# First attention of a two-layer trunk: transposes of the probabilities moved from pair p-1 to pair p-2

## What was changed

A second pair of probability buffers is added, chosen by the parity of the pair. The transposes, their copies, the value products and the writing of the result of pair p-2 (not p-1) now stand in step p; the loops of ScalarE and VectorE get one step more. On TensorE step 7 has four pieces of the output projection in place of seven, and the pieces behind it are dealt out anew. The two transposes of pairs 5, 6 and 7 follow each other directly.

```diff
--- before.py
+++ after.py
@@ -209,6 +209,8 @@
         sm = sb("sm", [P, 2, 6, TT])
         work = sb("work", [P, 8 * S + 3 * (CHUNK + S) + 3 * S])
 
+        p_odd = sb("p_odd", [P, 2, S])
+
         def view(at, *shape):
             size = int(np.prod(shape))
             v = work[:, at:at + size]
@@ -223,7 +225,7 @@
         raw_a, qt_a, va = view(0, 2, S), view(3 * S, 2, S), view(5 * S, NC, P)
         swapped = [m_q, r_kv]
         kpad, vpad = view(PAD, 2, CHUNK + S), view(PAD + 2 * (CHUNK + S), CHUNK + S)
-        p_a = [view(7 * S, S), view(PAD + 3 * (CHUNK + S), S)]
+        p_a = [[view(7 * S, S), view(PAD + 3 * (CHUNK + S), S)], [p_odd[:, 0, :], p_odd[:, 1, :]]]
         pt_a = view(PAD + 3 * (CHUNK + S) + S, 2, S)
 
         P_AT = [P * i * (i + 1) // 2 for i in range(TT)]
@@ -667,10 +669,10 @@
             for e in range(2):
                 last = a.activation(kpad[e * HD:(e + 1) * HD, 1, CHUNK:CHUNK + S], qt_a[HD:P, 0, :], ACT.Copy)
             last.then_inc(k_late, 1)
-            for p in range(PAIRS + 1):
-                if p > 0:
+            for p in range(PAIRS + 2):
+                if p > 1:
                     for e in range(2):
-                        act.wait_ge(t_full, 2 * (p - 1) + e + 1)
+                        act.wait_ge(t_full, 2 * (p - 2) + e + 1)
                         a.activation(pt_a[:, e, :], TA[e][:, :], ACT.Copy).then_inc(pt_done, 1)
                         if e == 0 and p + 1 < PAIRS:
                             raw(2 + p)
@@ -683,13 +685,13 @@
                     for e in range(2):
                         act.wait_ge(mx_ready, 2 * p + e + 1)
                         for i in range(TT):
-                            a.activation(p_a[e][:, i * P:(i + 1) * P], SC[e][:, i * P:(i + 1) * P], ACT.Exp,
+                            a.activation(p_a[p % 2][e][:, i * P:(i + 1) * P], SC[e][:, i * P:(i + 1) * P], ACT.Exp,
                                          bias=sm[:, e, 1, i:i + 1], scale=SCALE_A,
                                          accum_out=sm[:, e, 3, i:i + 1])
                         a.activation(sm[:, e, 2, :], sm[:, e, 1, :], ACT.Exp,
                                      bias=sink[:, 2 * p + e:2 * p + e + 1]).then_inc(exp_done, 1)
-                if p > 0:
-                    head_pair_out(p - 1)
+                if p > 1:
+                    head_pair_out(p - 2)
             n = square(n + 2 + PAIRS, G_FFN2)
             n = ffn(n, G_FFN1 + KD)
             n = ffn(n, G_MIX + KD)
@@ -1006,13 +1008,13 @@
                         dve.wait_ge(exp_done, 2 * p + e + 1)
                         step_done(v.tensor_tensor(sm[:, e, 4, :], sm[:, e, 3, :], sm[:, e, 2, :], ALU.add))
                         step_done(v.reciprocal(sm[:, e, 5, :], sm[:, e, 4, :]))
-                        pe3 = p_a[e].rearrange("p (i k) -> p i k", i=TT)
+                        pe3 = p_a[p % 2][e].rearrange("p (i k) -> p i k", i=TT)
                         v.tensor_tensor(pe3, pe3, sm[:, e, 5, :].unsqueeze(2).to_broadcast([P, TT, P]),
                                         ALU.mult).then_inc(p_ready, 1)
                 if p + 1 < PAIRS:
                     low(n + 3 + p + AHEAD)
-                if p > 0:
-                    pair_out(p - 1)
+                if p > 1:
+                    pair_out(p - 2)
             n = square(n + 2 + PAIRS, 1.0, G_FFN2, late=1)
             n = ffn(n, M_A, G_FFN1 + KD)
             n = ffn(n, M_A + 2, G_MIX + KD)
@@ -1318,7 +1320,7 @@
                     else:
                         pe.wait_ge(pt_done, 2 * (p - 1) + e + 1)
                     for i in range(TT):
-                        last = t.transpose(TA[e][:, i * P:(i + 1) * P], p_a[e][:, i * P:(i + 1) * P], ident)
+                        last = t.transpose(TA[e][:, i * P:(i + 1) * P], p_a[p % 2][e][:, i * P:(i + 1) * P], ident)
                     last.then_inc(t_full, 1)
 
             def scores_a(p):
@@ -1359,27 +1361,27 @@
 
             out_a = n + 2 + PAIRS
             for p in range(PAIRS):
-                if p == 0:
-                    normed(n, 3)
+                if p < 2:
+                    normed(n, 3 + p)
                 elif p + 1 < PAIRS:
-                    normed(n, 3 + p, lambda: transposes_a(p - 1, (0,)), 7)
-                    transposes_a(p - 1, (1,))
+                    normed(n, 3 + p, lambda: transposes_a(p - 2, (0,)), 7)
+                    transposes_a(p - 2, (1,))
                 else:
-                    out_part(out_a, 0, 0, 5)
-                    out_part(out_a + 1, 0, 0, 2)
-                    transposes_a(p - 1, (0,))
-                    transposes_a(p - 1, (1,))
+                    out_part(out_a, 0, 0, 4)
+                    transposes_a(p - 2)
                 scores_a(p)
-                if p > 0:
-                    outputs_a(p - 1)
-
+                if p > 1:
+                    outputs_a(p - 2)
+
+            out_part(out_a, 0, 4, 5)
+            out_part(out_a + 1, 0, 0, 5)
+            transposes_a(PAIRS - 2)
+            outputs_a(PAIRS - 2)
             out_part(out_a, 0, 5, 6)
-            out_part(out_a + 1, 0, 2, 6)
-            transposes_a(PAIRS - 1, (0,))
-            out_part(out_a + 2, 0, 0, 4)
-            transposes_a(PAIRS - 1, (1,))
+            out_part(out_a + 1, 0, 5, 6)
+            out_part(out_a + 2, 0, 0, 6)
+            transposes_a(PAIRS - 1)
             outputs_a(PAIRS - 1)
-            out_part(out_a + 2, 0, 4, 6)
             for c in (6, 7):
                 for j in range(3):
                     out_part(out_a + j, 0, c, c + 1)
```

## The computation

```python
q, k = apply_rope(q, cos, sin), apply_rope(k, cos, sin)
kb, vb = band(k), band(v)                        # own and preceding chunk of 64
logits = einsum('bnqhgd,bnkhd->bnhgqk', qc, kb) * (64 ** -0.5)
logits = where(valid, logits, -inf)
probs = softmax(concatenate([logits, sink], -1))[..., :-1]
out = einsum('bnhgqk,bnkhd->bnqhgd', probs, vb)
x = x + out.reshape(b, s, 1024) @ w_out
```

## Baseline

| what | value |
| --- | --- |
| time, median of 3 runs | 1811.55 us (1810.66 to 1811.99) |
| the profiled execution: time, span | 1812.13 us, 1810.3 us |
| TensorE matmul busy | 1789.5 us (99%) |
| VectorE busy | 919.2 us (51%) |
| ScalarE busy | 621.3 us (34%) |
| TensorE's share of the chain that ended last | 92% |

### Profiler output for the unedited kernel

The page is one execution under the profiler, slowest core; times in us unless marked ns, Lnnn a source line. Parts: engine busy times, 40 slices in busy tenths (PEclk is TensorE's granted clock), DMA queues, the critical chain, the costliest instruction groups (busy, mean ns, idle before and its releaser), DMA issues.

```text
span 1810.3 us, 23131 instructions
## 1 busy us (share of the span) xinstructions
PE 1789.5 (99%) x8521; PEld 1464.2 (81%) x8521; DVE 919.2 (51%) x1392; ACT 621.3 (34%) x1054; POOL 141.7 (8%) x120
## 2 busy tenths in 40 slices
PE   8999999999999999999999999999999999999998
PEld 6888888887788888888888888888766788888887
DVE  5543443468654434445543343456798544344375
ACT  5322222346543222223332231233465443122222
POOL 0100100011011001010110010100000011010010
PEclk9999999999999999999999999999999999999999
DMA  6433333233233333323333333334112333333321
GB/s 174 124 94 93 102 95 90 85 108 90 77 105 103 94 93 102 95 87 95 106 95 99 95 97 97 90 89 123 28 38 64 91 95 107 102 93 104 93 94 58
DMA packets 316402, 170.50 MB, mean 94 GB/s; under 512 B 13297, under 2 KB 311470, under 8 KB 316334
## 3 DMA queue, kind: packets, MB, share of 16 engines
q1 hardware_dynamic: 315168, 167.60, 32.0%
q10 hardware_dynamic: 1166, 2.01, 0.4%
HBM read 163.03 MB, written 2.10 MB: 91 GB/s over the span
## 4 chain that ended last, share of the span: by engine, by line
PE 92%; DVE 4%; issue 1%; ACT 1%; DMA 1%; SPq 0%; POOL 0%; DVEq 0%; POOLq 0%; ACTq 0%
PE bank L1183 29%; PE bank L1185 28%; PE bank L1184 28%; PE bank L1440 1%; PE bank L1464 1%; PE bank L1452 1%; DMA w_raw<-ffn_gu 0%; ACT w_hi L563 0%; PE bank L1321 0%; DVE w_lo L788 0%; PE bank L1351 0%; PE bank L1197 0%; PE bank L1336 0%; DMA r_kv<-work 0%; DVE sm L1085 0%
## 5 line engine op out<-in xcount | busy, mean ns | idle before, releaser
L1183 PE MATMUL bank<-h_hi,w_hi 128*128 128x512 f32 x1520 | 594.2, 391 | 0.2 <-DVE h_lo L816 0.2
L1185 PE MATMUL bank<-h_hi,w_lo 128*128 128x512 f32 x1520 | 591.7, 389 | 0.0
L1184 PE MATMUL bank<-h_lo,w_hi 128*128 128x512 f32 x1520 | 591.5, 389 | 0.0
L788 DVE TENSOR_TENSOR w_lo<-w_raw,w_hi 128x1024 fp32r<-128x1024 f32 (+2 forms) x316 | 391.3, 1239 | 309.9 <-ACT w_hi L563 301.3
L563 ACT ACTIVATE w_hi<-w_raw 128x1024 fp32r<-128x1024 f32 (+2 forms) x316 | 316.8, 1003 | 288.3 <-PE bank L1185 271.1
L1183 PEld LDWEIGHTS bank<-h_hi,w_hi 128*128 128x128 f32 x1520 | 285.4, 188 | 59.9 <-DVE h_lo L816 0.6
L1185 PEld LDWEIGHTS bank<-h_hi,w_lo 128*128 128x128 f32 x1520 | 285.3, 188 | 59.7
L1184 PEld LDWEIGHTS bank<-h_lo,w_hi 128*128 128x128 f32 x1520 | 285.4, 188 | 58.3
L1183 PE MATMUL bank<-y_hi,w_hi 128*128 128x512 f32 x784 | 306.2, 391 | 0.7 <-DVE w_lo L788 0.7
L1185 PE MATMUL bank<-y_hi,w_lo 128*128 128x512 f32 x784 | 305.1, 389 | 0.0
L1184 PE MATMUL bank<-y_lo,w_hi 128*128 128x512 f32 x784 | 305.1, 389 | 0.0
(11 more groups left out here) (161 smaller groups left out, 1056.4 us busy)
## 6 DMA issues: line engine op xcount, KB each, us to landing
w_raw<-ffn_gu SPq DMA_DIRECT2D x176, 512.0 KB, 3.8
w_raw<-ffn_d SPq DMA_DIRECT2D x70, 512.0 KB, 3.9
w_raw<-ffn_d SPq DMA_DIRECT2D x24, 384.0 KB, 3.3
w_raw<-a_in SPq DMA_DIRECT2D x10, 512.0 KB, 3.9
w_raw<-a_out SPq DMA_DIRECT2D x8, 512.0 KB, 4.3
w_raw<-b_out SPq DMA_DIRECT2D x8, 512.0 KB, 3.7
w_raw<-b_in SPq DMA_DIRECT2D x5, 512.0 KB, 3.9
w_raw<-b_qup SPq DMA_DIRECT2D x16, 144.0 KB, 2.3
```

The costliest lines, as they stand in the source:

```text
L788: last = v.tensor_tensor(w_lo[:, sl, 0:k, 0:m], w_raw[:, sl, 0:k, 0:m], w_hi[:, sl, 0:k, 0:m].bitcast(F32), ALU.subtract)
L1183: t.matmul(b[:, :], wh, hi[:, c, :], start=c == 0, stop=False)
L1184: t.matmul(b[:, :], wh, lo[:, c, :], start=False, stop=False)
L1185: last = t.matmul(b[:, :], wl, hi[:, c, :], start=False, stop=c == k - 1)
```

## Measured

New time over old: 1.0015, so close to no change.

The changed kernel took 1813.89 us (median of 20 runs, 1812.64 to 1817.08), the kernel before 1811.40 us (median of 20 runs, 1810.41 to 1816.23): 1.0015 times as long, 95% interval 1.0009 to 1.0021. The profiled execution of the changed kernel took 1814.94 us. It is slower by about 2.5 us, under 0.2%.

A forecast was written before the change was run, and what follows sets the result against it. TensorE was taken to bound the stretch, so only its waits count: about 2.65 us added (1.95 and 0.7) less 0.75 us won gives net 1.9 us slower, forecast 1813.4 us, range 1811.3 to 1815.0.

The forecast's parts named there:

- A wait of about 1.95 us in step 7: Step 7, value products: with four pieces instead of seven TensorE arrives 2.1 us sooner and waits about 1.95 us for their bank.
- A second wait of 0.7 us for ScalarE's copy of the transposed probabilities, at pair 6: Pair 6: value products now right behind its transposes, as at pair 7, wait 0.7 us for the copy out of the bank.
- The transposes' 1.9 us of waiting won: Transposes waiting until VectorE had scaled the probabilities: three waits, 1.9 us in all, one of 1.3 us, go.
- the long wait given back behind the scores: Value products behind the scores: TensorE, 1.3 us sooner, waits about 1.15 us for VectorE to free their bank; 0.75 us won in all.
- The change leaves every instruction in place and moves some; all that it can win or lose is waiting: Whole changed stretch on TensorE: only waits change; about 2.65 us added, 0.75 us won, net 1.9 us.

## Afterwards

### Why the prediction's sum held and where its steps missed

The main cause of the outcome is the number of output-projection pieces in step 7, four in place of seven. TensorE reached the value products of pair 5 sooner than VectorE could free their bank and waited 1.76 to 1.78 us in all three traces that have these four pieces, the lag and nothing put into the pause. With seven pieces put back the changed kernel fell from 1815.28 us (its rerun) to 1813.23 us, and, where GpSimd's product for the rotation was also held behind VectorE's weight subtraction, from 1813.59 to 1811.28 us. The four pieces put into the kernel before, with nothing else changed, made it 2.3 us slower (1813.85 against 1811.58 us). With seven pieces and GpSimd held back, the lag of two steps itself neither won nor lost anything measurable (1811.28 against 1811.77 us for the kernel before on the same chip).

**A wait of about 1.95 us in step 7: right.** It was read from two rows of the trace before: the bank had been free for 0.15 us when the value products came, and three pieces of 0.7 us were taken out ahead of them. It measured 1.78 us. The edit moved work of an engine that was never idle there, and what it moved had been covering VectorE.

**A second wait of 0.7 us for ScalarE's copy of the transposed probabilities, at pair 6: right.** It measured 0.74 us, as at pair 7.

**The transposes' 1.9 us of waiting won, the long wait given back behind the scores: right in mechanism, the returned wait too large.** The transposes no longer wait. The value products of the step in which a transfer comes late wait for their bank in their place: 0.53 to 1.06 us in the six traces with the lag, against a forecast of 1.15. Which step it is changes from one execution to the next. Taking one consumer out of VectorE's row of work won little, since the other consumer hangs on the end of the same row.

**"The change leaves every instruction in place and moves some; all that it can win or lose is waiting": this step failed.** Instructions took longer than before, for two reasons.

The first is VectorE against GpSimd. With the transposes gone from step 1, TensorE finishes the next query projection sooner, and GpSimd's product for the rotation starts at about the time of VectorE's weight subtraction (410.14 against 410.05 us); in the trace before, it started as that one ended (410.78 against 410.81 us). Where GpSimd began first, the subtraction took 2.31 us in place of 1.22, twice, and TensorE waited 0.55, 0.27 and 1.16 us behind it. Where VectorE began first, GpSimd's product took 2.30 us in place of 1.28, and in that trace TensorE had no such waits: the product was needed only after the transfer. A wait that puts VectorE first made every one of these subtractions take 1.22 us, and TensorE's three waits were gone; the kernel took 1813.59 us, 1.82 us above the kernel before, where the changed kernel lay 2.49 and 3.70 us above it in its two measurements. With seven pieces as well, the runs without this wait fell into two groups, 1810.9 to 1811.6 and 1813.2 to 1813.9 us, and those with it all lay at 1810.6 to 1812.05 us. The Trainium skill, "SBUF — State Buffer", section "Who interferes with whom", states that a VectorE instruction with two inputs in SBUF contends with a GpSimd instruction that reads SBUF, and that the issue order decides which of the two blocks; these traces agree, in both orders.

The second is TensorE's clock. In one of the three traces with the wait of step 7 the granted clock behind it was 0.50 (1.2 GHz) for some 3.3 us, which cost 1.45 us; in two others, with waits of 1.77 and 1.76 us, it stayed at 1.00. The Trainium skill, "TensorE: Matmul & The Clock Gate", section "What's actually happening", says "the default state is throttled, and activity releases the throttle"; that the fall stood behind TensorE's longest pause of this stretch agrees, and the two equal pauses without a fall show that the pause alone does not decide. In what share of executions it falls is not shown directly, but the mean granted clock of whole executions is on record for these runs: 0.998 in the execution whose trace shows the fall, 0.999 in the two without. Of the 42 runs with the pause 8 have 0.998; of the 33 with seven pieces or with the pause filled by matmuls none has, and of 54 runs of the kernel before 2 have. This points to the pause; that the other low runs fell at the same place is not shown, and the run with the pause filled has a median only 0.84 us lower, with ranges that overlap.

The forecast of 1813.4 us lay 0.5 us under the measured 1813.89 us, and that is partly luck. The waits that it named come to a net 1.23, 1.14 and 1.57 us in the first trace, in the rerun and in the trace with GpSimd held back, against 1.9 us forecast. The changed stretch grew by 2.49, 3.14 and 1.48 us in them: what is left over in the first trace is about the clock's 1.45 us, in the rerun about the 2.0 us of waits behind the long subtractions, and in the third nothing. Smaller waits and unforecast costs nearly made up for each other.

### What to carry to other kernels

Where one engine is never idle, a piece of its work that stands ahead of a wait is cover for the engine that it waits for: before moving it, read how long the awaited thing had been ready when the work ended (here 0.15 us) and take that as all the room there is. If a lag is put between two stages, look for the other consumer at the end of the same row of work, which keeps the old pace. And when a start moves, look at what GpSimd and VectorE then do at the same moment: an order between them, put down as a wait on the one that is not urgent, cost TensorE no wait here and took away some 2 us of waits that other traces show.

### What was not expected of the hardware

A subtraction of 128x1024 on VectorE with both inputs in SBUF took 1.22 us alone and 2.31 us when a GpSimd product of 128x512 had begun 0.2 to 0.4 us ahead of it (that product took 1.63 and 1.44 us, having begun before VectorE's preceding instruction ended); the product took 1.28 us alone and 2.30 us when it began 0.09 us behind the subtraction. The first case cost TensorE about 2 us, the second nothing. Which of them an execution has goes with some tenths of a microsecond in a transfer: VectorE's rotation ahead of the subtraction waited 0.73 and 0.75 us for its transfer in the two traces with GpSimd first, and 0.22 and 0.25 us in the two with VectorE first.

TensorE's granted clock fell to 0.50 behind a pause of 1.78 us in one execution and not behind pauses of 1.77 and 1.76 us in two others.
